# Decoder step on 8 cores: the first output-projection unit is multiplied inside the heads, the sample sums earlier

### What does this kernel compute?

```python
xp = xp + 0.5 * swiglu(rmsnorm(xp, norm_ffn1[i]), ffn1_wg[i], ffn1_wu[i], ffn1_wd[i])
hp = rmsnorm(xp, norm_mix[i])
# layer 0: 16 heads of 64
qp, kp, vp = qkv_project(hp, attn_w_qkv[j], attn_q_norm[j], attn_k_norm[j])
op = sb_prompt(qp, kp, vp, bias)          # a = sigmoid(z) * prod of (1 - sigmoid(z)) of later keys; a @ v
# the samples: the same over 512 cached positions, gathered by page_table
os_ = sb_attend(qs, k_all, v_all, bias, q_pos, k_pos)
xp = xp + op.reshape(Bp, Tp, D_MODEL) @ attn_w_o[j]
xs = xs + os_.reshape(Bs, Ts, D_MODEL) @ attn_w_o[j]
# then swiglu 2 and the embedding of layer 0; layer 1 has a causal convolution module as its mixer
```

### What does the change do?

The split of the first projection unit (`lo` 8 in DVE_STEPS is the low part of unit U_OUT) moves from before the scan of head 10 to behind the seventh key tile (`keys` 6). The unit's 12 matmuls move from behind the last `out` to between `value_t` 7 and `turned` 15, with PSUM banks reserved ahead. The sample sums move from the two sides of `value_t` 7 to behind `out` 5, with their evacuation; `hi` 10 (unit U_OUT + 2) moves behind `value_t` 7.

```diff
@@ PE_STEPS
-    ("out", 5), ("turned", 12), ("half", 30), ("value_t", 6), ("turned", 13), ("half", 31), ("out", 6), ("turned", 14),
-    ("sample", 0), ("value_t", 7), ("turned", 15), ("sample", 1), ("out", 7),
+    ("out", 5), ("sample", 0), ("sample", 1), ("turned", 12), ("half", 30), ("value_t", 6), ("turned", 13), ("half", 31), ("out", 6), ("turned", 14),
+    ("value_t", 7), ("projected", 0), ("turned", 15), ("out", 7),
@@ ACT_STEPS
-    ("sigmoids", 13), ("sigmoids", 14), ("out", 5), ("turned", 12), ("sigmoids", 15), ("value_t", 6), ("turned", 13),
-    ("out", 6), ("turned", 14), ("hi", 10), ("value_t", 7), ("turned", 15), ("sampled", 0), ("out", 7),
+    ("sigmoids", 13), ("sigmoids", 14), ("out", 5), ("sampled", 0), ("turned", 12), ("sigmoids", 15), ("value_t", 6), ("turned", 13),
+    ("out", 6), ("turned", 14), ("value_t", 7), ("hi", 10), ("turned", 15), ("out", 7),
@@ DVE_STEPS
-    ("keys", 5), ("evac", ("k", 7)), ("out", 3), ("sums", 6), ("lo", 8), ("product", 10), ("weights", 10),
-    ("evac", ("v", 4)), ("sums", 7), ("product", 11), ("weights", 11), ("keys", 6), ("evac", ("v", 5)), ("keys", 7),
+    ("keys", 5), ("evac", ("k", 7)), ("out", 3), ("sums", 6), ("product", 10), ("weights", 10),
+    ("evac", ("v", 4)), ("sums", 7), ("product", 11), ("weights", 11), ("keys", 6), ("lo", 8), ("evac", ("v", 5)), ("keys", 7),
     ("out", 4), ("lo", 9), ("product", 12), ("weights", 12), ("evac", ("v", 6)), ("product", 13), ("out", 5),
-    ("weights", 13), ("product", 14), ("weights", 14), ("product", 15), ("weights", 15), ("evac", ("v", 7)), ("out", 6),
-    ("lo", 10), ("sampled", 0), ("out", 7),
+    ("weights", 13), ("product", 14), ("weights", 14), ("sampled", 0), ("product", 15), ("weights", 15), ("evac", ("v", 7)), ("out", 6),
+    ("lo", 10), ("out", 7),
@@ TensorE
+            def projected(u0, n, out, hi, lo, ready, event):
+                b, kh = divmod(n, 2)
+                unit_ready(u0 + n)
...
+                ready(kh)
+                active_unit(u0 + n, [(hi, lo, 4 * kh + k, k * NB, NB, out[b], kh == 0 and k == 0, kh == 1 and k == 3) for k in range(4)],
+                            (2, lambda: x_turned(event, 0)) if n == 2 else None)
...
+            heads_out = bank(), bank()
...
+                elif what == "projected":
+                    projected(U_OUT, n, heads_out, o_hi, o_lo, heads_ready, 0)
...
-            projection(U_OUT, o_hi, o_lo, heads_ready, 0)
+            for n in range(1, 4):
+                projected(U_OUT, n, heads_out, o_hi, o_lo, heads_ready, 0)
```

More of the change, by code:

```diff
@@ L755, in sample_values, with bank, heads_ready @@
                     finish(ins, o)
+            used = [0]
+            def bank():
+                used[0] += 1
+                return (used[0] - 1) % 4
+            def projected(u0, n, out, hi, lo, ready, event):
+                b, kh = divmod(n, 2)
+                unit_ready(u0 + n)
+                if u0 + n in NATIVE:
+                    pe.wait_ge(c_ok, kh + 1)
+                    native_unit(u0 + n, c_f, [(4 * kh + k, k * NB, NB, out[b], kh == 0 and k == 0, kh == 1 and k == 3) for k in range(4)])
+                    return
+                ready(kh)
+                active_unit(u0 + n, [(hi, lo, 4 * kh + k, k * NB, NB, out[b], kh == 0 and k == 0, kh == 1 and k == 3) for k in range(4)],
+                            (2, lambda: x_turned(event, 0)) if n == 2 else None)
+            def heads_ready(kh):
+                pe.wait_ge(o_lo_ok, (kh + 1) * NH // 4)
+                pe.wait_ge(evac, OUTS)
+            heads_out = bank(), bank()
             for what, n in PE_STEPS:
@@ L807, in x_turned @@
                 ins.then_inc(n_mm, 1)
[L809 to L822, removed]
             def hidden_turned(i, j):
@@ L941, in glu_turned @@
                 ins.then_inc(g_mm, 1)
-            def heads_ready(kh):
-                pe.wait_ge(o_lo_ok, (kh + 1) * NH // 4)
-                pe.wait_ge(evac, OUTS)
-            projection(U_OUT, o_hi, o_lo, heads_ready, 0)
+            for n in range(1, 4):
+                projected(U_OUT, n, heads_out, o_hi, o_lo, heads_ready, 0)
             ffn(0)
@@ L951, in _ @@
             conv()
-            projection(U_COUT, c_hi, c_lo, lambda kh: pe.wait_ge(c_lo_ok, kh + 1), 4)
+            conv_banks = bank(), bank()
+            for n in range(4):
+                projected(U_COUT, n, conv_banks, c_hi, c_lo, lambda kh: pe.wait_ge(c_lo_ok, kh + 1), 4)
             ffn(2)
```

### Where does the old version spend its time?

How to read it: one execution, slowest core, us unless ns; L and a number is a source line. 1 busy time by engine, 2 the same in 40 slices (tenths; PEclk the granted TensorE clock), 3 DMA queues, 4 the chain that set the end, 5 groups by cost and what they waited for, 6 DMA issues and landing times.

```text
span 937.4 us, 11749 instructions; the slowest of 8 cores (931.0 to 937.4 us)
## 1 busy us (share of the span) xinstructions
PE 892.8 (95%) x4064; PEld 665.0 (71%) x4064; DVE 631.8 (67%) x536; ACT 500.2 (53%) x533; POOL 119.5 (13%) x79
## 2 busy tenths in 40 slices
PE   5999999999999999999999999998999988899997
PEld 4788888888888888667777767765666655567764
DVE  3564433444334446868876589988888879789886
ACT  4442312222212223556875587767877656787765
POOL 0100000000000005347485010000000016000000
PEclk9999999999999999999999999999999999999999
DMA  8443222232222233645435899999999999599993
GB/s 272 156 148 122 90 89 90 96 116 103 91 90 89 91 108 118 204 164 168 161 116 74 255 319 339 335 338 335 330 336 343 332 331 293 102 310 341 338 336 119
DMA packets 29562, 191.94 MB, mean 205 GB/s; under 512 B 3584, under 2 KB 3872, under 8 KB 7872
## 3 DMA queue, kind: packets, MB, share of 16 engines
q1 hardware_dynamic: 24992, 179.06, 57.7%
q0 software_dynamic: 2848, 9.87, 4.1%
q10 hardware_dynamic: 1664, 2.26, 0.9%
HBM read 189.87 MB, written 1.30 MB: 204 GB/s over the span
## 4 chain that ended last, share of the span: by engine, by line
PE 66%; DMA 15%; DVE 10%; ACT 4%; issue 4%; ACTq 0%; DVEq 0%; SPq 0%
PE ps L558 46%; PE ps L628 13%; DMA w_raw<-weights 7%; DVE w_lo L1344 7%; DMA w_more<-weights 6%; ACT w_hi L971 3%; PE ps L639 2%; DMA x<-xt 1%; PE ps L710 1%; PE ps L734 1%; PE ps L722 1%; PE ps L666 0%; DVE stats L1355 0%; PE ps L692 0%; DVE y_raw L1717 0%
## 5 line engine op out<-in xcount | busy, mean ns | idle before, releaser
L1344 DVE TENSOR_TENSOR w_lo<-w_raw,w_hi 128x2048 fp32r<-128x2048 f32 x107 | 248.2, 2327 | 67.9 <-ACT w_hi L971 67.3
L971 ACT ACTIVATE w_hi<-w_raw 128x2048 fp32r<-128x2048 f32 x107 | 204.1, 1911 | 122.9 <-PE ps L558 81.9
L558 PE MATMUL ps<-h_hi,w_hi 128*128 128x512 f32 x480 | 192.4, 401 | 12.2 <-DVE h_lo L1350 10.9
L558 PE MATMUL ps<-h_lo,w_hi 128*128 128x512 f32 x480 | 188.3, 392 | 0.0
L558 PE MATMUL ps<-h_hi,w_lo 128*128 128x512 f32 x480 | 188.3, 392 | 0.0
L1344 DVE TENSOR_TENSOR w_lo<-w_more,w_hi 128x2048 fp32r<-128x2048 f32 x57 | 129.8, 2288 | 20.4 <-ACT w_hi L971 19.9
L628 PE MATMUL ps<-w_hi,n_hi 128*96 128x512 f32 x312 | 124.3, 398 | 11.3 <-DVE n_lo L1591 5.7
L971 ACT ACTIVATE w_hi<-w_more 128x2048 fp32r<-128x2048 f32 x57 | 109.4, 1922 | 31.7 <-DMA w_more<-weights 18.3
L628 PE MATMUL ps<-w_lo,n_hi 128*96 128x512 f32 x312 | 122.4, 392 | 0.0
L628 PE MATMUL ps<-w_hi,n_lo 128*96 128x512 f32 x312 | 122.2, 392 | 0.0
L558 PEld LDWEIGHTS ps<-h_hi,w_hi 128*128 128x128 f32 x480 | 91.3, 190 | 33.9 <-issue 15.4
(11 more groups left out here) (234 smaller groups left out, 1085.5 us busy)
## 6 DMA issues: line engine op xcount, KB each, us to landing
w_raw<-weights SPq DMA_DIRECT2D x109, 1024.0 KB, 15.0
w_more<-weights SPq DMA_DIRECT2D x60, 1024.0 KB, 18.4
x<-xt ACTq DMA_DIRECT2D x4, 512.0 KB, 9.5
w_raw<-weights SPq DMA_DIRECT2D x2, 512.0 KB, 5.3
con<-consts SPq DMA_DIRECT2D x1, 384.0 KB, 12.6
out_y<-x_tok SPq DMA_DIRECT2D x2, 192.0 KB, 2.1
out_k<-k_t POOLq DMA_DIRECT2D x1, 256.0 KB, 2.9
s_conv<-state POOLq DMA_DIRECT2D x1, 240.0 KB, 10.5
```

What stands on the lines that cost most here:

```text
L558: ins = pe.matmul(slot(o), wt[:, pair_slot(u), w], mv[:, k, 0:SEQ], start=first and n == 0, stop=last and n == 2)
L971: act.activation(w_hi[:, n % SPLIT, :], raw(u), ACT.Copy).then_inc(split_hi, 1)
L1344: dve.tensor_tensor(w_lo[:, n % SPLIT, :], raw(SPLITS[n]), w_hi[:, n % SPLIT, :].bitcast(F32), ALU.subtract).then_inc(split_lo, 1)
```

### How long did it take before?

| what | value |
|---|---|
| time, median of 3 runs | 939.51 us (938.48 to 1019.39) |
| profiled execution: its own time | 939.01 us |
| profiled execution: span of the slowest core, of all cores | 937.4 us, 931.0 to 937.4 us |
| busy on that core: PE, DVE, ACT, POOL | 95%, 67%, 53%, 13% |
| weights stream (queue q1) | 179.06 MB |
| chain that ended last, by engine | PE 66%, DMA 15%, DVE 10%, ACT 4%, issue 4% |

### Did it help?

About level: a run takes 0.19% more time than it did.

The changed kernel takes 939.72 us (median of 17 runs, 938.20 to 942.51) against 937.92 us for the kernel before, beside it: ratio 1.0019, 95% interval 1.0011 to 1.0026, so 1.8 us slower. The forecast was 937.5 us, 1.5 us faster. "Opening" is the first load into the second four raw places. Counts of matmuls are counts of the trace's records, which has two for each of a sum's eight matmuls.

A forecast was written before the change was run, and what follows sets the result against it. The prediction took TensorE's fixed order, with waits for VectorE, to bound the kernel up to the last value tile, then the weights stream. 0 from the opening and -1.5 us from the fuller queue gave 937.5 us, range 933.5 to 941.5 us.

The forecast's parts named there:

- What bounds this stage: Up to the last value tile TensorE's fixed order, then the weights stream from 518.60 us; moving its start moves the end.
- The term for the low part: Before head 10's scan: removing the 5.48 us split returns 1.9 us of wait and 1.4 to 1.6 of clock, about -3.4 us.
- strongest way to a slower kernel: VectorE late with sixth value tile or seventh scores, TensorE at half clock, samples' 3.5 us uncompensated: 943 us; no own chance.
- The term for the sums: Two sample sums, 1.71 us each, move ahead of the last two halves: +3.5 us, so the opening stays within about 1 us.
- The term for the early unit and the fuller queue: Behind the opening: first projection unit 2.8 us instead of 4.38, projection ends about 5 us earlier, stream gains 1 to 1.5 us.
- three slow slices of the stream: Slices of 4 us from 528 to 540 us at 332, 303 and 299 GB/s, against about 340 later: worth 1 to 1.5 us.
- The sum: Whole change: 0 from the opening, -1.5 us from the fuller queue, giving 937.5 us.

### Why the forecast went the wrong way

**The main cause.** The samples' sums were moved from behind the reopening of the weights stream to ahead of it, back to back. In both profiles of the changed kernel that run of 32 one-column matmuls (two records for each of the kernel's 16; 3.7 to 5.1 us) is followed on all eight cores by TensorE at half clock for much of a half tile, on the slowest core 4.5 us for 12 matmuls instead of 2.8. The stretch from `out` 5 to `out` 6 grew by 6.2 us, 3.6 for the sums at full clock and 2.6 for the clock, and the stream opened 4.0 us later, since another part of the change had won back 2.1 us ahead of it. With only the sums moved the kernel before took 3.8 us longer (mean of core spans; ratio 1.0043, 1.0030 to 1.0056). With the same sums still ahead of the opening but a half tile between them, the changed kernel took 937.4 us instead of 939.7 (mean of core spans 2.1 us less, standard error 0.3), level with the kernel before (1.0007, 0.9990 to 1.0025), and its opening came 2.9 us earlier.

**What bounds this stage** (the forecast: TensorE's order up to the last half tile, then the weights stream, so that what moves the opening, the first load into the second four raw places, moves the end): half right. After about 610 us the stream sets the pace, some 3.1 us for a unit. But between the opening and 545 us it was not full: the raw places come free at the projection's pace, so both count. Three openings show that the opening alone does not decide: 2.4 us earlier with only the low part moved and 2.6 us earlier with the sums put back behind the last half tile gave -0.4 and +0.1 us at the end, and the changed kernel's 4.0 us gave 1.9. The bytes that the DMA engines had moved between 480 and 600 us follow the end better, by the table of stages of all cores:

| kernel | opening, us | GB/s, 480 to 600 us | bytes short of before, as time at 336 GB/s | mean span against before |
|---|---|---|---|---|
| before | 518.0 | 250.4 | | |
| changed | 522.0 | 245.1 | 1.9 us | +1.9 us |
| only the low part moved | 515.5 | 251.4 | -0.4 us | -0.4 us |
| only the sums moved | 524.4 | 235.8 | 5.2 us | +3.8 us |
| changed, sums behind the last half tile | 515.4 | 248.1 | 0.8 us | +0.1 us |
| changed, sums apart | 519.1 | 251.6 | -0.4 us | -0.1 us |

The fourth column is the difference in GB/s times 120 us over 336 GB/s, the rate from 600 to 700 us. Openings and GB/s are of one profile each. The order agrees and the sizes within 1.4 us; it is a reading that fits, not a separate test.

**The term for the low part** (moving it from before head 10's scan was to bring the opening 3.4 us forward): the wait of 1.77 us was on every core, the half clock that followed it only on four of the eight, and the forecast had taken one of the four. The mean gain up to `out` 4 was 2.8 us. Of that 0.7 us went again by `out` 5, since the low part (3.99 us) and the last key tile behind it (2.30 us) both ran beside GpSimd, and TensorE waited some 0.5 us for VectorE ahead of the sixth value tile's transposes: the slack on VectorE that the forecast counted on was not quite there. Net -2.1 us. The forecast's strongest way to a slower kernel named this wait, but laid the fall of the clock to it, and that came from the sums.

**The term for the sums** (moving them ahead of the opening was to cost 3.5 us, which the low part's gain would cancel): this is the step that failed. It measured 6.2 us. Their length was read from a place where each stood alone, 1.71 us. Two in a row took 3.7 to 5.1 us, already partly at half clock, and the half tile behind them paid again. The signs were in the trace before: there too TensorE fell to half clock around 524 us, right behind the two sums, and the forecast put that down as a gain of the early projection unit without asking what had caused it. When the sums were put back behind the last half tile, with the projection unit next to them, that unit ran at half clock again.

**The term for the early unit and the fuller queue** (the projection was to end 5 us earlier, of which the stream could use only 1.5 us): right in direction, near in size, and not for its reason. The projection's last matmul starts at 539.0 us (mean of the cores) against 537.8 before, 1.2 us later. The three slow slices of the stream that the forecast priced lack 1.0 us at 340 GB/s. Yet with the first unit put back behind the heads, ScalarE rounded the later units 3.2 us later and the kernel ended 1.8 us later (cores 0 to 3 of another chip): more than half of the pace came through, and that this is close to 1.5 is luck. With the unit put back the change lost 3.8 us on these cores instead of 2.1. In the changed kernel 3.1 of the opening's 4.0 us were given back: from unit U_OUT + 7 on ScalarE began each 0.9 us later than before.

**The sum.** Measured part by part on the mean of core spans: the low part -0.4 us and the sums +3.8 us, each alone on the kernel before, and the early unit -1.8 us, within the change and on another chip; together +1.6 us where the whole change showed +1.9 to +2.1 us. The forecast had 0 from the opening and -1.5 from the early unit.

### What carries over to other kernels?

What matmuls of one column cost depends on their neighbours: read the granted clock behind them where they stand now, and keep matmuls of many columns between them; here a half tile between two runs of 16 was worth 2.6 us in the stretch that holds them. Ahead of a stream that waits for a buffer, count both what delays its first load and what frees its later places; here neither alone gave the time. And read a gain from all cores: a fall of the clock seen on the slowest one was on only half of them.

### What did the runs show of the hardware?

- TensorE can be busy for the whole of a stretch and still be granted half clock: 8.00 of 8.00 us busy at 0.65, behind 32 matmuls of one column each, and 0.57 to 0.84 on the eight cores of that profile (512 to 520 us). With 16 of them, a half tile of 12 matmuls of 512 columns, and then the other 16, seven of eight cores held 1.00 over the same 8 us. The two levels show as 0.43 us and 0.23 us from one 512-column matmul to the next. The Trainium skill, in "TensorE: Matmul & The Clock Gate", Part 1, says that the clock of the array is set by how busy TensorE has been lately, and that half rate is the default. The two levels show here, but the profile's busy time does not tell when the clock falls: it is 8.00 of 8.00 us at 0.65 and at 1.00.
- VectorE's split of a unit (two inputs in SBUF) took 2.28 us alone, 3.99 us and 5.48 us beside GpSimd's operations on whole pages, and GpSimd's operation beside it 4.2 us instead of 2.4. The rows of the changed kernel read like turns, one whole operation each, and not like sharing:

```profile
494.95 2.35 POOL L1851 TENSOR_TENSOR page<-page,aw 128x1024 f32<-128x1024 f32 x1
...
497.44 4.27 POOL L1855 TENSOR_TENSOR page<-page 128x1024 f32<-128x1024 f32 x1
```

  The split that starts at 495.46 us ends at 499.45, 2.15 us after the first of these, and the second ends 2.26 us after the split. The scan, whose row lies in PSUM, took 1.22 us beside the same GpSimd work. The Trainium skill's "GPSIMD Engine Reference", section 1, Specifications, names this: the two share their way into SBUF, with contention where a VectorE instruction has two SBUF inputs. The trace agrees.
